# Latent queries of a two-layer encoder trunk in six tiles: nope and rope apart, rows exchanged for the rotation by three engines

## The edit

The queries are computed as four tiles of two nope heads each and two tiles of four rope heads each, in three loads of 256 columns instead of four; the doubled, exchanged rope columns are gone. ScalarE writes the gained tiles, VectorE multiplies them by the spread roots, GpSimd multiplies the rope tiles by the cosine and the exchanged sine table, and ScalarE places the sine products in the rows of the query where TensorE's scores read them. The exchange of halves happens on the key side, in the join matrices. The roots of the queries' means stand earlier in the even attention; in the odd one, the mean of cq stands a load later, and the work between query loads, gates, keys and values has a new order. Cut to its core:

```diff
+    q_nope = at("q_nope", [P, 4, S], F32, R + 32 * K)
+    q_rope = at("q_rope", [P, 2, S], F32, R + 44 * K)
+    def rope_row(h):
+        return 64 * (1 - h % 2) + 32 * (h // 2 % 2)
@@ weight loads (SyncE) @@
-            sp.dma_start(dst[:, :, 0:96], src[:, :, he:he + 96]).then_inc(raw_landed[n % 2], 16)
-            sp.dma_start(dst[:, :, 128:160], src[:, :, ho + 64:ho + 96]).then_inc(raw_landed[n % 2], 16)
-            sp.dma_start(dst[:, :, 192:256], src[:, :, ho:ho + 64]).then_inc(raw_landed[n % 2], 16)
+            if j == 1:
+                for h in range(HEADS):
+                    c = P * (h // 4) + rope_row(h)
+                    sp.dma_start(dst[:, :, c:c + 32], src[:, :, 96 * h + 64:96 * h + 96]).then_inc(raw_landed[n % 2], 16)
+            else:
+                for i in range(4):
+                    h = 2 * j + i
+                    sp.dma_start(dst[:, :, 64 * i:64 * i + 64], src[:, :, 96 * h:96 * h + 64]).then_inc(raw_landed[n % 2], 16)
@@ GpSimd @@
-        uq_swap(2)
-        uq_swap(3)
+        for r in range(2):
+            pool.wait_ge(oq_scaled, 5 + r)
+            if r:
+                pool.wait_ge(oq_turned, 5)
+            pool.tensor_tensor(kr[:, r, :], q_rope[:, r, :], tables[:, TAB_TURN:TAB_TURN + S], ALU.mult).then_inc(oq_turned, 1)
+            pool.wait_ge(oq_turned, 5 * r + 1)
+            for h in range(4 * r, 4 * r + 4):
+                a = rope_row(h)
+                pool.tensor_tensor(o_q[a:a + 32, h, :], q_rope[a:a + 32, r, :], tables[a:a + 32, TAB_KEY:TAB_KEY + S], ALU.mult
+                                   ).then_inc(oq_turned, 1)
@@ ScalarE @@
+        rms(M_EQ, ps[:, 6, :], 1)
+        rms(M_EQ + 1, ps[:, 7, :], 1)
         through(4)
         ...
         act.activation(sq[:, 0, :], e_k[:, :], ACT.Square).then_inc(e_k_squared, 1)
-        rms(M_EQ, ps[:, 6, :], 1)
-        rms(M_EQ + 1, ps[:, 7, :], 1)
...
-        def q_squares(j, b0):
+        def q_tiles(j, b0):
             ...
+            for i in range(2):
+                dst = q_rope[:, i, :] if j == 1 else q_nope[:, j + i, :]
+                act.activation(dst, ps[:, b0 + i, :], ACT.Copy, scale=g_col(G_OQR if j == 1 else G_OQN)).then_inc(oq_gained, 1)
+        def q_place(r):
+            act.wait_ge(oq_turned, 5 * r + 1)
+            for h in range(4 * r, 4 * r + 4):
+                a = rope_row(h)
+                b = a - 32 if h // 2 % 2 else a + 32
+                act.activation(o_q[b:b + 32, h, :], kr[a:a + 32, r, :], ACT.Copy).then_inc(oq_placed, 1)
...
+        q_tiles(2, 6)
         through(107)
+        rms(M_OQ + 1, ps[:, 5, :], 1)
+        through(108)
         gelu_table()
         through(109)
+        q_place(0)
         for j in range(4):
             act.wait_ge(u_scaled, j + 1)
             act.activation(u_c[:, j, :], u_c[:, j, :], ACT.Gelu_apprx_tanh).then_inc(u_ready, 1)
-        q_squares(2, 4)
-        through(110)
+        act.wait_ge(u_ready, 1)
         rms_table()
-        q_squares(3, 6)
         yc_square(0)
+        key_squares(0)
         yc_square(1)
-        key_squares(0)
-        rms(M_OQ + 1, ps[:, 3, :], 1)
+        q_place(1)
         yc_square(2)
         yc_square(3)
+        act.wait_ge(oq_turned, 10)
         key_squares(1)
@@ VectorE @@
-                STT(out=o_q[:, h, :], in0=ps[:, b0 + i, :], scalar=g_col(G_OQO if h % 2 else G_OQE),
-                    in1=tables[:, tab:tab + S], op0=ALU.mult, op1=ALU.mult).then_inc(oq_turned, 1)
-                TT(o_q[:, h, :], ps[:, b, :], o_q[:, h, :], ALU.mult).then_inc(oq_scaled, 1)
+            for h in range(4 * r, 4 * r + 4):
+                a = 64 * (h % 2)
+                TT(o_q[a:a + 64, h, :], ps[a:a + 64, 4 + h // 2 % 2, :], q_nope[a:a + 64, h // 2, :], ALU.mult
+                   ).then_inc(oq_scaled, 1)
+            if r == 0:
+                for i in range(2):
+                    TT(q_rope[:, i, :], ps[:, 6 + i, :], q_rope[:, i, :], ALU.mult).then_inc(oq_scaled, 1)
@@ TensorE @@
+        for g in range(4):
+            MM(ps[32 * g:32 * g + 32, 7, 256:384], mean32[:, 0:P:4], mean32, start=True, stop=True)
...
-            if j == 1:
+            if j == 2:
                 cq_mean()
...
         cu_load(0)
-        q_sums(0, 4)
-        cu_load(1)
-        spread(M_OQ, (4, 5, 6, 7))
-        cu_load(2)
-        cu_load(3)
-        pe.wait_ge(oq_scaled, 2)
-        q_load(2, 4)
-        pe.wait_ge(u_scaled, 4)
+        q_sums_0()
+        q_load(2, 6)
+        cu_load(1, q_sums_1)
+        cu_load(2, q_spread_0)
+        cu_load(3, q_spread_1)
         pe.wait_ge(cv_normed, 4)
         for g0 in range(0, 8, 2):
+            pe.wait_ge(u_scaled, g0 // 2 + 1)
             for t, g in ((t, g) for t in range(QT) for g in (g0, g0 + 1)):
                 ...
-        ins.then_inc(gates_mixed, 1)
-        pe.wait_ge(oq_scaled, 4)
-        q_load(3, 6)
+            ins.then_inc(gates_mixed, 1)
...
         key_tiles(0)
-        pe.wait_ge(gates_ready, 4)
-        q_sums(1, 3)
         key_tiles(1)
-        spread(M_OQ + 1, (0, 1, 2, 3))
+        pe.wait_ge(gates_ready, 1)
+        value_tiles(0, 0, 0)
         pe.wait_ge(ok_squared, 4)
         pe.wait_ge(ok_gained_dve, 1)
         sums4(4, [mean64[:, 48:80]] * 4, [k_sq[:, p, :] for p in range(4)])
-        pe.wait_ge(oq_scaled, 5)
-        value_tiles(0, 0, 0)
-        pe.wait_ge(oq_scaled, 7)
+        pe.wait_ge(gates_ready, 3)
         value_tiles(0, 1, 2)
+        pe.wait_ge(gates_ready, 4)
+        value_tiles(1, 0, 3)
         pe.wait_ge(ok_gained, 2)
         pe.wait_ge(ok_gained_dve, 2)
         spread(M_OK, (4, 5, 6, 7))
-        pe.wait_ge(oq_scaled, 6)
         pe.wait_ge(yc_summed, 4)
         mean(M_OC, 1, ones, acc[:, :])
-        pe.wait_ge(oq_scaled, 8)
-        value_tiles(1, 0, 3)
```

More of the change, by code:

```diff
@@ L44 @@
 E_Q, E_KV, E_AIN, E_AC, E_AB, E_OUT = 0, 4, 6, 10, 14, 18
[L45 to L49, removed]
+FFN_IN = (26, 121)
+FFN_OUT = (70, 165)
+O_CQ, O_CKV, O_CV, O_UKV, O_OUT = 92, 96, 100, 111, 113
+O_UQ, O_CU = (104, 105, 107), (106, 108, 109, 110)
+N_LOADS = 187
 (M_MIX0, M_EQ, M_EK, M_EB, M_EA, M_FFN0, M_MIX1, M_CQ, M_CKV, M_KR, M_OQ, M_OK, M_OC, M_OD,
@@ L57 @@
 G_FFN0, G_MIX1, G_FFN1, G_EA, G_EB, G_CONV, G_OOUT = 0, 8, 16, 24, 28, 32, 44
-G_CQ, G_CKV, G_V, G_EQ, G_EK, G_OQE, G_OQO, G_OK, G_KR = 52, 55, 57, 61, 62, 63, 64, 65, 66
+G_CQ, G_CKV, G_V, G_EQ, G_EK, G_OQN, G_OQR, G_OK, G_KR = 52, 55, 57, 61, 62, 63, 64, 65, 66
 N_GAINS = 67
 N_SMALL = 768
-TAB_KEY, TAB_EVEN, TAB_ODD = 0, 512, 1024
+TAB_KEY, TAB_TURN = 0, 512
 def load_width(n):
@@ L100, in load_dmas @@
     if n in O_UQ:
-        return 3
+        return 8 if n == O_UQ[1] else 4
     return 1
@@ L107, in landed @@
     return 16 * sum(load_dmas(m) for m in range(n % RAW_SLOTS, n + 1, RAW_SLOTS))
-GAIN_DMAS = 10 + 6 + 3 + 4 + 6
+GAIN_DMAS = 10 + 6 + 2 + 4 + 6
 def program(nc, x, mix_norm, ffn_norm, w_ffn_in, w_ffn_out, e_w_in, e_conv, e_q_gain, e_k_gain,
@@ L146, in program @@
     ident, ones = small[:, 0:128], small[:, 128:256]
-    mean64, mean_even, mean_odd, turn = (small[:, P * i:P * i + P] for i in (2, 3, 4, 5))
-    tables = sb("tables", [P, 3 * S])
+    mean64, mean32, sel32, turn = (small[:, P * i:P * i + P] for i in (2, 3, 4, 5))
+    tables = sb("tables", [P, 2 * S])
     gains = sb("gains", [P, N_GAINS])
@@ L157, in program @@
     swapped = sb("swapped", [P, P])
+    turn_keys = sb("turn_keys", [P, P])
     tiny = sb("tiny", [P, 16, 8])
@@ L336, in program @@
     kr_joined = sem("kr_joined")
-    kr_added = sem("kr_added")
     kr_rotated = sem("kr_rotated")
@@ L348, in program @@
     oq_squared = sem("oq_squared")
+    oq_gained = sem("oq_gained")
     oq_turned = sem("oq_turned")
+    oq_placed = sem("oq_placed")
     oq_scaled = sem("oq_scaled")
@@ L474, in _ @@
             sp.dma_start(alibi[rows, w, :, :], biases[rows, :, k0:k0 + P]).then_inc(tables_loaded, 16)
-        sp.dma_start(tables[:, :], c_tables).then_inc(tables_loaded, 16)
+        sp.dma_start(tables[:, TAB_KEY:TAB_KEY + S], c_tables[:, 0:S]).then_inc(tables_loaded, 16)
+        for a in range(0, P, 64):
+            sp.dma_start(tables[a:a + 32, TAB_TURN:TAB_TURN + S], c_tables[a + 32:a + 64, 0:S]).then_inc(tables_loaded, 16)
+            sp.dma_start(tables[a + 32:a + 64, TAB_TURN:TAB_TURN + S], c_tables[a:a + 32, 0:S]).then_inc(tables_loaded, 16)
         for s0, c0 in ((E_AIN, 0), (E_AC, 1024), (E_AB, 512)):
@@ L587, in _ @@
                 row(rows[r:r + 1, 64 * i:64 * i + 64], g[0:1, 0:64])
[L588 to L594, removed]
+        for i in range(2):
+            row(rows[G_OQN:G_OQN + 1, 64 * i:64 * i + 64], o_q_gain[0:1, 0:64])
+        for i in range(4):
+            row(rows[G_OQR:G_OQR + 1, 32 * i:32 * i + 32], o_q_gain[0:1, 64:96])
         for i in range(2):
@@ L604, in _ @@
                            .broadcast_to([64, 4, P])).then_inc(biases_loaded, 16)
+        pool.wait_ge(means_loaded, 16)
+        pool.memset(mean32[:, :], 0.0).then_inc(columns_set, 1)
+        pool.wait_ge(columns_set, 2)
```

(141 more changed lines are left out.)

5 lines of the change are left out of this document (1 added, 4 removed).

## What the kernel has to compute

```python
def apply_rope(x, cos, sin):
    half = x.shape[-1] // 2
    x1, x2 = x[..., :half], x[..., half:]
    return jnp.concatenate([x1 * cos - x2 * sin, x2 * cos + x1 * sin], axis=-1)

def latent_attention(cq, ckv, kr, q_a_gain, kv_a_gain, w_uq, w_ukv, q_gain, k_gain):
    b, s = cq.shape[:2]
    q = (rmsnorm(cq, q_a_gain) @ w_uq).reshape(b, s, MLA_HEADS, NOPE_DIM + ROPE_DIM)
    kv = (rmsnorm(ckv, kv_a_gain) @ w_ukv).reshape(b, s, MLA_HEADS, NOPE_DIM + V_DIM)
    k_nope, v = kv[..., :NOPE_DIM], kv[..., NOPE_DIM:]
    q_nope = rmsnorm(q[..., :NOPE_DIM], q_gain[:NOPE_DIM])
    q_rope = rmsnorm(q[..., NOPE_DIM:], q_gain[NOPE_DIM:])
    k_nope = rmsnorm(k_nope, k_gain[:NOPE_DIM])
    k_rope = rmsnorm(kr, k_gain[NOPE_DIM:])
    q_rope = apply_rope(q_rope, cos[:, None, :], sin[:, None, :])
    k_rope = apply_rope(k_rope, cos, sin)
    ...
    # chunk-causal softmax attention of q on k, v
```

## Baseline

| | us |
|---|---|
| median of 3 runs (1103.79 to 1104.7) | 1103.94 |
| profiled execution, own time | 1103.62 |
| its span in the profile | 1101.8 |
| TensorE (PE) busy | 1091.3 (99%) |
| VectorE (DVE) busy | 557.4 (51%) |
| ScalarE (ACT) busy | 426.1 (39%) |
| GpSimd (POOL) busy | 104.0 (9%) |

### Its profile

One profiled execution on the slowest core, in us unless ns is written; L12 is line 12 of the kernel. 1 busy time (PEld: TensorE's weight loads), 2 busy tenths in 40 slices (PEclk: granted clock), 3 DMA queues, 4 the chain that ended last, 5 costly groups with the idle time before them and its releaser, 6 DMA issues.

```text
span 1101.8 us, 13776 instructions
## 1 busy us (share of the span) xinstructions
PE 1091.3 (99%) x5148; PEld 882.0 (80%) x5148; DVE 557.4 (51%) x790; ACT 426.1 (39%) x679; POOL 104.0 (9%) x126
## 2 busy tenths in 40 slices
PE   9999999999999999999999999999999999999998
PEld 7787788888888888888878765788888888888887
DVE  6787967444344333242476589656334433453321
ACT  5756445333223222131456558545223322322110
POOL 6000000010001000000102023000001100100000
DMA  7513233333332323232233200233333233327431
GB/s 230 168 58 91 64 115 96 96 95 95 95 95 95 98 98 99 101 100 83 72 93 101 83 17 2 77 119 92 102 98 101 80 114 95 95 77 175 112 126 46
DMA packets 103241, 106.00 MB, mean 96 GB/s; under 512 B 26267, under 2 KB 79968, under 8 KB 103200
## 3 DMA queue, kind: packets, MB, share of 16 engines
q1 hardware_dynamic: 85488, 103.04, 30.2%
q10 hardware_dynamic: 16656, 2.10, 1.1%
q0 software_dynamic: 1056, 0.30, 0.1%
HBM read 101.23 MB, written 2.10 MB: 94 GB/s over the span
## 4 chain that ended last, share of the span: by engine, by line
PE 47%; DVE 2%; ACT 1%; issue 0%; ACTq 0%
PE ps L1766 15%; PE ps L1767 14%; PE ps L1768 14%; PE ps L2260 1%; PE ps L2232 1%; ACT o_p L1118 0%; PE ps L2246 0%; DVE tiny L1667 0%; DVE o_k L1595 0%; PE ps L2173 0%; PE ps L1818 0%; PE ps L1799 0%; PE ps L1811 0%; DVE o_p L1695 0%; PE ps L2103 0%
## 5 line engine op out<-in xcount | busy, mean ns | idle before, releaser
L1186 DVE TENSOR_TENSOR w_lo<-raw,w_hi 128x1024 fp32r<-128x1024 f32 (+2 forms) x192 | 224.6, 1175 | 397.6 <-ACT w_hi L727 396.0
L727 ACT ACTIVATE w_hi<-raw 128x1024 fp32r<-128x1024 f32 (+2 forms) x192 | 194.3, 1016 | 446.7 <-PE ps L1768 417.0
L1766 PE MATMUL ps<-h_hi,w_hi 128*128 128x512 f32 x912 | 357.6, 392 | 0.0
L1767 PE MATMUL ps<-h_lo,w_hi 128*128 128x512 f32 x912 | 355.1, 389 | 0.0
L1768 PE MATMUL ps<-h_hi,w_lo 128*128 128x512 f32 x912 | 355.1, 389 | 0.0
L1766 PEld LDWEIGHTS ps<-h_hi,w_hi 128*128 128x128 f32 x912 | 171.2, 188 | 39.5 <-issue 4.4
L1768 PEld LDWEIGHTS ps<-h_hi,w_lo 128*128 128x128 f32 x912 | 171.2, 188 | 36.0
L1767 PEld LDWEIGHTS ps<-h_lo,w_hi 128*128 128x128 f32 x912 | 171.2, 188 | 35.5 <-issue 0.5
L610 POOL TENSOR_TENSOR ffn_t<-ffn_t,row_scale 128x512 f32<-128x512 f32 x40 | 50.9, 1294 | 604.7 <-ACT ffn_t L941 604.7
L1767 PE MATMUL ps<-w_lo,act_hi 128*128 128x512 f32 (+1 forms) x178 | 68.8, 387 | 0.0
L1768 PE MATMUL ps<-w_hi,act_lo 128*128 128x512 f32 (+1 forms) x178 | 68.8, 387 | 0.0
(11 more groups left out here) (334 smaller groups left out, 1169.8 us busy)
## 6 DMA issues: line engine op xcount, KB each, us to landing
raw<-in_w_ffn_in SPq DMA_DIRECT2D x88, 512.0 KB, 3.5
raw<-in_w_ffn_out SPq DMA_DIRECT2D x44, 512.0 KB, 3.7
raw<-in_e_w_in SPq DMA_DIRECT2D x17, 512.0 KB, 3.8
raw<-in_o_w_in SPq DMA_DIRECT2D x8, 512.0 KB, 3.6
raw<-in_o_w_out SPq DMA_DIRECT2D x8, 512.0 KB, 3.5
raw<-in_e_w_out SPq DMA_DIRECT2D x8, 256.0 KB, 3.8
raw<-in_e_w_out SPq DMA_DIRECT2D x4, 512.0 KB, 4.1
out_tok<-x_blocks ACTq DMA_DIRECT2D x16, 128.0 KB, 2.5
```

Source lines behind the costliest of these rows:

```text
L727: ins = act.activation(dst, src, ACT.Copy)
L1186: ins = TT(dst, src, high, ALU.subtract)
L1766: MM(dst, st_hi, mv_hi, start=start, stop=False)
L1767: MM(dst, st_hi, mv_lo, start=False, stop=False)
```

## A guess before measuring

The prediction took TensorE, busy for 1091 of 1102 us, to bound the kernel. Gains of 6.6 us less waits of 0.9 and 1.5 us gave 4.2 us saved: 1099.8 us, range 1097.2 to 1102.4.

## On the chip

The edit hardly moved the run time (+0.14%).

| | before | after |
|---|---|---|
| median, us | 1103.96 (21 runs) | 1105.64 (21 runs, 1104.72 to 1106.92) |
| profiled execution, own time | 1103.62 | 1105.01 |
| its span | 1101.8 | 1103.2 |
| TensorE busy | 1091.3 | 1087.1 |
| span less TensorE's busy time | 10.5 | 16.1 |

The ratio is 1.0014, with a 95% interval of 1.0008 to 1.002: slower by a seventh of a per cent. TensorE has 4.2 us less to do, and stands idle 5.6 us longer (16.1 - 10.5).

A forecast was written before the change was run, and what follows sets the result against it.

The forecast's parts named there:

- 18 products fewer: Latent queries on TensorE: three loads of 18 products instead of four, predicted to save 4.1 us.
- the smaller spread: Second spread of the roots on TensorE: two banks instead of four, predicted to save 0.6 us.
- the new selection matrix: Four more small TensorE products for this matrix, predicted to cost 0.4 us.
- The waits for a root: Even attention: query roots move ahead of the keys' work, predicted to remove TensorE's wait of 1.4 us.
- for the sums of cq: Later mean of cq, predicted to take away 0.9 us of TensorE waiting.
- The gate products wait 0.9 us for the first u tile: Gate products directly follow the last u load: one DVE tile and hand-over, predicted to cost about 0.9 us.
- 1.5 us of waiting at the key sums: Part of ScalarE's added 6.6 us stands before the second key squares; TensorE predicted to wait 1.5 us.
- GpSimd's row products end before the first scores need them: GpSimd's row products, expected to finish before the first scores need them; no time was charged.
- The strongest way to the other side: ScalarE's 6.6 us all on the gelu-to-scores chain, plus 0.9 us for gates: 1104.8 us; no separate chance given.
- the list of what is given back: The predicted new TensorE waits: 0.9 us at the gate products and 1.5 us at the key sums.

## Afterwards

### Why the prediction was wrong

**Main cause.** The change took 4.2 us of busy time from TensorE (1091.3 to 1087.1 us), but TensorE stood idle 5.6 us longer (span less busy time, 10.5 to 16.1 us). Part of the work that it took or moved ahead was what TensorE did while the latent attention's chain ran over the engines: gates, key tiles, key squares, sums, roots, spread, scores. The chain did not get shorter; on the contrary, the new order put other work ahead of its links. The largest new wait is one of 2.30 us, ahead of the key sums, for the second key squares. With ScalarE's order alone changed (these squares ahead of four row placements and of the last two squares of the gated tiles) the wait was gone, and the kernel took 1102.73 us instead of 1105.64 us. The changed kernel's median also holds a fall of TensorE's clock: in 11 of its 21 executions the mean granted clock was 0.998 instead of 1.000, and these took 1106.28 us against 1104.94 us (medians). In the kernel with that order mended it was 1.000 in all 11.

Point by point:

- *18 products fewer save 4.1 us, the smaller spread 0.6 us, the new selection matrix costs 0.4 us.* Right as work in sum: 4.3 us foreseen, 4.2 us of busy time measured. Two small terms were off and nearly cancel: the second spread, with half the products, still took 1.05 us to TensorE's next product (628.17 to 629.22), where one with twice as many took 1.07 us before (612.44 to 613.51), and the small products with the new matrix took 0.66 us instead of 0.44 us, 0.2 us more. Wrong as time, see the main cause. With one value tile computed twice ahead of the key sums, 1.4 us more work by the wait that it filled, the kernel took 1104.9 us, the same as the changed kernel at the full clock (1104.94 us): TensorE's work there is no time.
- *The waits for a root (1.4 us) and for the sums of cq (0.9 us) go away.* Both did. But the even attention gave 0.7 us back 20 us later, at the first loads of the next branch (`conv_h`, at 74.06 us; the wait for the root had ended at 54.03 us). And a new wait of 1.2 us came at the sums of the key rows (`kr_sq`), 16 us behind the moved mean of cq. That the moved mean and the new order of cq's and ckv's tiles bring this wait is read from the trace and was not tried alone.
- *The gate products wait 0.9 us for the first u tile.* Right: 1.0 us.
- *1.5 us of waiting at the key sums, because ScalarE's added operations stand ahead of the key squares.* The place was right; the size (2.30 us) was not, and the reason was half of it. ScalarE's busy time grew by 8.1 us (426.1 to 434.2), not 6.6 us: a placement took 0.63 us and a gain copy 0.70 us, where 0.55 us was read from a row of two squares that overlap. With the placements alone moved away the wait was still 2.21 us, and the time at the full clock 1104.85 us. With the key squares alone moved ahead of the gated tiles' last squares it was 1.14 us, and the time 1103.92 us. With both moves it was gone. The second hold comes from VectorE, whose gated tiles those squares need: the second pair begins 6.4 us behind the first key tile, where it began 2.2 us behind it before. By the trace 1.9 us of that is one pair that takes 3.21 us beside GpSimd's products instead of 1.28 us, and about 2 us is that the query load between the gate products and the key tiles, which gave VectorE time, is gone. The prediction priced the query load ahead of the gate products and not this one. Neither share was tried alone.
- *GpSimd's row products end before the first scores need them.* They do, at 640.3 us against 653.6 us. What they cost VectorE on the way was not in the sum.
- *The strongest way to the other side, all of ScalarE's 6.6 us on the chain, 1104.8 us.* The time came close to this (1105.64 us) by coincidence: between the first and the second key squares stood no more of ScalarE's added work than 2.59 us of placements, and those alone did not hold them; ScalarE was idle for 2.74 us ahead of the gelu and for 2.15 us ahead of the first gated square, so what was added earlier held nothing there.

**The step that failed** is the list of what is given back. It held two waits, 0.9 us at the gate products and 1.5 us at the key sums, 2.4 us together. The profile shows, beside these two (1.0 and 2.3 us), four more from the new order: 1.2 us at the key rows' sums, 1.1 us for the copy of the rotated key rows, 1.4 us at the first scores for their masks and 0.7 us in the even attention. That is 7.7 us, against 6.6 us foreseen as gained, and fits the 1.0 us by which the executions at the full clock are slower (1104.94 against 1103.96 us). So 4.4 us of the miss are waits that the prediction put at nothing, and 0.9 us are the two that it had too small. The fall of the clock, which it left out too, makes 0.7 us of the median (1105.64 against 1104.94 us).

Of the four, one was tried alone; the cause of the other three is read from the order and the trace. The copy of the rotated key rows stands on VectorE behind the low half of a weight load. That load came late because the split of the load that had its buffer now stands behind the root for keys and values: that split was finished at 586.0 us, where it had been at 579.2 us. The copy moved ahead of the late load's low half took the wait away; with the key squares already moved it gave 0.95 us, and the kernel took 1101.78 us, 2.0 us less than the kernel before (ratio 0.9982, 0.9973 to 0.9991). Without the key squares moved the median hardly fell (1105.32 us), with the mean clock at 0.998 in 9 of 11 executions; those nine were 0.9 us below the changed kernel's executions with the fall (1105.37 against 1106.28 us, medians). The 1.4 us at the first scores remained in every kernel; one value tile used to run between the last mean and the scores, and now runs ahead of the spread. Putting it back was not tried.

### What to carry to other kernels

Work taken from a busy engine is time only where no wait behind it takes up what is won: before counting it, ask which chain of the other engines it covered, and what covers that chain now. When a reordering takes filler away, look through every in-order engine for what stands ahead of the chain's next link, and move several holds together as well as one by one: of two that lie side by side, one taken away alone gave 0.1 us of a wait of 2.3 us here and the other 1.2 us. Where a wait is taken away and the time stays, look whether the next stretch ran at the same clock before calling the move worthless.

### What the runs showed of the hardware

- **The clock.** In the kernel with the copy moved alone, TensorE waited 2.35 us, worked for 0.9 us, and then went on at a granted clock of 0.50, the 1.2 GHz level, from about 645.95 to 649.36 us (products of 256 columns 0.21 us apart instead of 0.12) before it was back at 2.4 GHz. From the key sums to the spread of their roots that took 1.4 us longer (5.52 against 4.14 us). With the placements moved alone, TensorE waited 2.21 us, worked for 1.6 us and was at 0.50 from about 647.00 to 650.42 us. The mean clock shows a fall (0.998) in 11 of 21, 9 of 11 and 5 of 11 executions of the three kernels whose profile has a wait of 2.2 to 2.35 us at the key sums, and in none of the 43 executions of the four variants where it is 1.14 us or less; one of these differs from the changed kernel only in 1.4 us of work that fills the wait. Such a wait is not the only occasion, though: the kernel before has none there, and shows 0.998 in 4 of 54 executions. In the changed kernel itself and in the kernel before no trace places the fall; their profiled executions had the full clock. The Trainium skill, "TensorE: Matmul & The Clock Gate", Part 1, says that in three measured kernels the granted share was 4 or 8 of 8 pulses and nothing between; the windows agree (0.50 and 1.00).
- **VectorE beside GpSimd.** In the changed kernel a pair of products with both inputs in SBUF took 3.21 us on VectorE beside GpSimd's products and 1.28 us without them, while the gate operation that reads PSUM and a bias from SBUF kept to 0.74 us each. The Trainium skill, "SBUF — State Buffer", Who interferes with whom, says that a VectorE instruction with two SBUF inputs contends with a GpSimd instruction that reads SBUF. This trace agrees.
- **Few partitions cost as much as many.** In the changed kernel GpSimd's product of 32 rows took 1.28 us (median of eight) and that of 128 rows 1.29 us; ScalarE's copy of 32 rows took 0.63 us, and its copy of 128 rows by 512 to split a tile 0.64 us.
- **Half of the spread cost as much as all of it.** TensorE's spread of roots with four recorded products of 32 rows took 1.05 us to the next product, and one with eight took 1.07 us.
